# Router logits from the un-normed x with pre-scaled weights, two norms moved behind the expert ranks, and expert numbers read one at a time

### What does this kernel compute?

```python
x = x + g1 * y_lat                                             # end of the mixer
h_lat = modulate(rmsnorm(x, norm_ffn[l]), sh2, sc2)            # h * (1 + scale) + shift
# layer 0 only: the same for the context tokens, with their own shift and scale
f = grouped_moe(h, w_router, router_bias, w_gate, w_up, w_down)

def grouped_moe(h, w_router, router_bias, ...):
    scores = sigmoid(h @ w_router)                             # (tokens, 16)
    sel = scores + router_bias
    ...                                                        # best of 4 groups, two best experts in it
    # every expert: (silu(h @ wg) * (h @ wu)) @ wd, weighted by its gate, summed
```

### Which lines change?

The router's weights are scaled, and multiplied by the shift, on GpSimd ahead of time, from a transposed copy of the modulation read back by SyncE. TensorE transposes x itself, its left half (channels 0 to 511) before the last update of the right half, and multiplies by the scaled weights. One more product gives shift @ W. The vector engine multiplies the logits by the root and adds that row. In the vector engine's order, tiles 0 and 1 of h are built ahead of the routing, tiles 2 and 3 after the ranks are written. SyncE reads an expert's number when a load first needs it. The router weights are loaded in another layout at the start.

```diff
         def route(dve, lk, S, T, norms_left):
...
+            dve.wait_ge(*S.at("lg", 1))
+            lk(dve.tensor_copy(r_bias, bank[4][:, E:3 * E].rearrange("p (t e) -> p t e", t=2)))
+            for j, i in enumerate(T):
+                ins = dve.scalar_tensor_tensor(out=sc[:, j * E:(j + 1) * E], in0=bank[4 + j][:, 0:E],
+                                               scalar=small[:, 12 + j:13 + j], in1=r_bias[:, kind(i), :],
+                                               op0=ALU.mult, op1=ALU.add)
+            ins.then_inc(S["lgd"], 1)
             dve.wait_ge(*S.at("lge", 1))
...
             if S.l == 0:
                 rank_experts(dve, lk)
+            norms_left()
             lk(dve.scalar_tensor_tensor(out=posm, in0=pos, scalar=1.0, in1=mf, op0=ALU.add, op1=ALU.mult))
...
+        def turn_modulation(eng, l):
+            for t in range(2):
+                eng.dma_start(mod_t[:, l, t, :, :].rearrange("p c k -> p (c k)"),
+                              mod_dram[l, 1, t, 0:2 * D].rearrange("(m p) -> p m", p=P),
+                              allow_slow_non_contiguous=True).then_inc(s_modt[l], 16)
...
                         store_modulation(sp, MSETS * DEPTH - 1)
+                        sp.wait_ge(s_mrow_sp, 64 * (MSETS * DEPTH - 1))
+                        for m in range(DEPTH):
+                            turn_modulation(sp, m)
                     wait_block_used(l, at)
...
-                    expert_of = [sp.value_load(ids[0:1, r:r + 1], min_val=0, max_val=E - 1) for r in range(E)]
+                    expert_of = {}
...
+                    if l == 0 and r not in expert_of:
+                        expert_of[r] = sp.value_load(ids[0:1, r:r + 1], min_val=0, max_val=E - 1)
...
-                pe.wait_ge(*S.at("xup", 2 * len(T)))
-                pe.wait_ge(s_wr, 32)
+                def turn_x(j, half):
+                    for k in range(4):
+                        o = (4 * half + k) * P
+                        ins = pe.transpose(bank[j][:, k * P:(k + 1) * P], x[:, T[j], o:o + P], ident)
+                    ins.then_inc(S[f"xt{half}"], 1)
+
+                def router(j, half):
+                    for k in range(4 * half, 4 * half + 4):
+                        ins = pe.matmul(bank[4 + j][:, 0:E], hT[:, k, T[j] * P:(T[j] + 1) * P],
+                                        wr_scaled[:, kind(T[j]), k, :], start=k == 0, stop=k == KD - 1)
+                    return ins
+
+                pe.wait_ge(*S.at("xup", len(T)))
+                for j in range(len(T)):
+                    turn_x(j, 0)
+                pe.wait_ge(*S.at("wrs", 1))
+                pe.wait_ge(*S.at("xup", len(T) + 1))
+                for k in range(KD):
+                    pe.matmul(bank[4][:, E:3 * E].rearrange("p (t e) -> p t e", t=2), ones_t, wr_shifted[:, k, :, :],
+                              start=k == 0, stop=k == KD - 1)
                 for j in range(len(T) + 1):
                     if j < len(T):
-                        transpose_of_h(S, NT, j)
+                        pe.wait_ge(*S.at("xup", len(T) + j + 1))
+                        pe.wait_ge(*S.at("xe0", j + 1))
+                        turn_x(j, 1)
+                        router(j, 0)
                     if j:
-                        i = T[j - 1]
-                        pe.wait_ge(*S.at("hev", 2 * (NT + j)))
-                        ins = product(bank[4][:, (j - 1) * E:j * E], lambda k: hT[:, k, i * P:(i + 1) * P],
-                                      lambda k: wr[:, k, :], KD)
+                        by_act = (len(T) + 1) // 2
+                        pe.wait_ge(*(S.at("xe1a", j) if j <= by_act else S.at("xe1d", j - by_act)))
+                        ins = router(j - 1, 1)
                 ins.then_inc(S["lg"], 1)
...
                 for j, i in enumerate(T):
+                    act.wait_ge(*S.at("xt0", j + 1))
+                    act.copy(hT[:, 0:4, i * P:(i + 1) * P], bank[j][:, :].rearrange("p (k t) -> p k t", k=4)
+                             ).then_inc(S["xe0"], 1)
+                for j, i in enumerate(T):
                     act.wait_ge(*S.at("xup", len(T) + j + 1))
                     squares(S, NT, j, i)
-                for j, i in enumerate(T):
-                    read_out_h(S, NT, j, i)
-                act.wait_ge(*S.at("lg", 1))
-                act.activation(r_sc[:, 0:len(T) * E], bank[4][:, 0:len(T) * E], ACT.Tanh, scale=0.5
-                               ).then_inc(S["lge"], 1)
+                    if j < (len(T) + 1) // 2:
+                        act.wait_ge(*S.at("xt1", j + 1))
+                        act.copy(hT[:, 4:8, i * P:(i + 1) * P], bank[j][:, :].rearrange("p (k t) -> p k t", k=4)
+                                 ).then_inc(S["xe1a"], 1)
+                act.wait_ge(*S.at("lgd", 1))
+                act.activation(r_sc[:, 0:len(T) * E], r_sc[:, 0:len(T) * E], ACT.Tanh, scale=0.5).then_inc(S["lge"], 1)
...
                 update(1)
+                for j in range((len(T) + 1) // 2, len(T)):
+                    dve.wait_ge(*S.at("xt1", j + 1))
+                    dve.tensor_copy(hT[:, 4:8, T[j] * P:(T[j] + 1) * P],
+                                    bank[j][:, :].rearrange("p (k t) -> p k t", k=4)).then_inc(S["xe1d"], 1)
                 norm_variance(S, len(T), NT)
                 norm_ready(S, NT)
-                for j, i in enumerate(T):
-                    norm_tile(S, NT, j, i)
-                route(dve, lk, S, T)
+                for j in range(2):
+                    norm_tile(S, NT, j, T[j])
+
+                def norms_left():
+
+                    for j in range(2, len(T)):
+                        norm_tile(S, NT, j, T[j])
+
+                route(dve, lk, S, T, norms_left)
...
-            pool.dma_start(wr[:, :, :], a["w_router"].rearrange("(p k) e -> p k e", p=P)).then_inc(s_wr, 16)
+            pool.dma_start(wr[:, :, :], a["w_router"].rearrange("(k p) e -> p k e", p=P)).then_inc(s_wr, 16)
...
                 load_shifts(l, 1)
+                pool.memset(ones_t, 1.0)
+                pool.wait_ge(s_wr, 32)
+                pool.wait_ge(s_modt[l], 32)
+                for t in range(2):
+                    shift, scale = (mod_t[:, l, t, c, :].unsqueeze(2).to_broadcast([P, KD, E]) for c in range(2))
+                    pool.tensor_tensor(wr_shifted[:, :, t, :], wr[:, :, :], shift, ALU.mult)
+                    ins = pool.tensor_tensor(wr_scaled[:, t, :, :], wr[:, :, :], scale, ALU.mult)
+                ins.then_inc(S["wrs"], 1)
```

More of the change, by code:

```diff
@@ L244, in trunk @@
         wr = sb("wr", [P, KD, E])
+        mod_t = sb("mod_turned", [P, DEPTH, 2, 2, KD])
+        wr_scaled = rt[:, 1024:1024 + 2 * KD * E].rearrange("p (t k e) -> p t k e", t=2, k=KD)
+        wr_shifted = lora[:, 0:2 * KD * E].rearrange("p (k t e) -> p k t e", k=KD, t=2)
+        ones_t = lora[:, 2 * KD * E:2 * KD * E + P]
         rbias = sb("rbias", [P, E])
@@ L258, in trunk @@
         s_ids = sem("experts_ranked")
+        s_modt = [sem(f"mod_turned_in_{l}") for l in range(DEPTH)]
         p_full = [sem(f"expert_w_full{s}") for s in range(SLOTS)]
@@ L272, in trunk @@
         counts = dict(
-            modn=32, modg=32, ss=2 * NT, var=2, rstd=2, h=2 * NT, tr=4 * NT, hev=4 * NT, lorain=64, pev=3 * NT,
+            modn=32, modg=32, ss=2 * NT, var=2, rstd=2, h=2 * NT, tr=2 * NT, hev=2 * NT, wrs=1, xt0=NT, xe0=NT, xt1=NT, xe1a=(NT + 1) // 2, xe1d=NT // 2, lgd=1, lorain=64, pev=3 * NT,
             rz=1, rcv=1, rcr=1, rcn=NT, ct=NT, cte=NT, turn=16, wq=1, eo=16, eoa=16, eod=12,
@@ L503, in trunk, with route @@
         r_wm = rcol(1508, 2 * NT).rearrange("p (c i) -> p c i", c=2)
-        def route(dve, lk, S, T):
+        def route(dve, lk, S, T, norms_left):
             n = len(T)
@@ L658, in trunk @@
         r_len = rcol(860, E)
+        r_bias = rcol(1280, 2 * E).rearrange("p (t e) -> p t e", t=2)
         r_key, r_rank, r_base, r_cap = (rcol(o, E) for o in (944, 960, 976, 880))
@@ L997, in of_tile, with transpose_of_h @@
                 return lambda k, i: v[:, k, i * P:(i + 1) * P]
[L999 to L1002, removed]
+            def transpose_of_h(S, j):
+                pe.wait_ge(*S.at("h", j + 1))
+                if j >= 2:
+                    pe.wait_ge(*S.at("hev", 2 * (j - 1)))
                 for k in range(KD):
-                    h = dealt(htok[j % 2], k, KD) if base else htok[j % 2][:, k * P:(k + 1) * P]
-                    ins = pe.transpose(bank[2 * (j % 2) + k // 4][:, (k % 4) * P:(k % 4 + 1) * P], h, ident)
+                    ins = pe.transpose(bank[2 * (j % 2) + k // 4][:, (k % 4) * P:(k % 4 + 1) * P],
+                                       htok[j % 2][:, k * P:(k + 1) * P], ident)
                     if k % 4 == 3:
@@ L1031, in _ @@
                 for j in range(NT):
-                    transpose_of_h(S, 0, j)
+                    transpose_of_h(S, j)
                 pe.wait_ge(*S.at("sl", in_split(NT - 1) + 1))
@@ L1348, in squares, with read_out_h @@
```

(10 more changed lines are left out.)

### Where does the old version spend its time?

One profiled execution on the slowest core, in us unless ns is written; L12 is line 12 of the kernel. 1 busy time (PEld: TensorE's weight loads), 2 busy tenths in 40 slices (PEclk: granted clock), 3 DMA queues, 4 the chain that ended last, 5 costly groups with the idle time before them and its releaser, 6 DMA issues. The chain is left out here.

```text
span 1472.7 us, 14465 instructions
## 1 busy us (share of the span) xinstructions
PE 1144.8 (78%) x5687; PEld 686.2 (47%) x5687; DVE 503.5 (34%) x1074; ACT 369.1 (25%) x784; POOL 146.3 (10%) x235
## 2 busy tenths in 40 slices
PE   3399889949997961999898935978798749777881
PEld 0286444538886851443333414745586623233330
DVE  0425654343334345211011036475455431000002
ACT  1233444433223220010001024445444301000001
POOL 2111122210000000010000020212100000000001
PEclk8599999979999955999999976989899869889996
DMA  9522477761311015999999961410146449999992
GB/s 341 174 93 90 190 283 277 302 253 58 115 58 57 0 58 204 427 425 427 426 428 427 407 217 38 150 58 2 57 172 235 193 170 423 428 429 427 427 405 101
DMA packets 58012, 347.95 MB, mean 236 GB/s; under 512 B 4736, under 2 KB 6800, under 8 KB 38480
## 3 DMA queue, kind: packets, MB, share of 16 engines
q1 hardware_dynamic: 46032, 300.39, 50.8%
q0 software_dynamic: 11616, 45.50, 8.1%
q10 hardware_dynamic: 288, 1.05, 0.2%
HBM read 332.66 MB, written 14.25 MB: 236 GB/s over the span
## 5 line engine op out<-in xcount | busy, mean ns | idle before, releaser
L1281 PE MATMUL bank<-wslot,arena 128*64 128x512 f32 (+1 forms) x672 | 267.5, 621 | 26.2 <-DMA hT<-in_w_expert_down 6.0
L991 PE MATMUL bank<-rounded 128*128 128x512 f32 (+2 forms) x560 | 214.3, 383 | 39.3 <-DVE rounded L1594 35.1
L992 PE MATMUL bank<-rounded 128*128 128x512 f32 (+2 forms) x560 | 212.9, 380 | 0.0
L993 PE MATMUL bank<-rounded 128*128 128x512 f32 (+2 forms) x560 | 212.9, 380 | 0.0
L1281 PE MATMUL bank<-arena 128*64 128x512 f32 (+1 forms) x416 | 196.1, 627 | 10.8 <-DMA wslot<-in_w_expert_up 4.5
L1594 DVE TENSOR_TENSOR rounded<-wslot,rounded 128x512 fp32r<-128x512 f32 (+1 forms) x176 | 114.7, 660 | 203.0 <-ACT rounded L1343 203.0
L1343 ACT CAST rounded<-wslot 128x512 fp32r<-128x512 f32 (+1 forms) x176 | 103.8, 595 | 243.5 <-PE bank L993 220.4
L1281 PEld LDWEIGHTS bank<-wslot,arena 128*64 128x64 f32 (+1 forms) x672 | 88.1, 152 | 134.8 <-issue 127.2
L991 PEld LDWEIGHTS bank<-rounded 128*128 128x128 f32 x560 | 108.2, 193 | 61.9 <-POOLq L319 18.3
L992 PEld LDWEIGHTS bank<-rounded 128*128 128x128 f32 x560 | 108.2, 193 | 19.5
L993 PEld LDWEIGHTS bank<-rounded 128*128 128x128 f32 x560 | 107.8, 193 | 19.6
(11 more groups left out here) (226 smaller groups left out, 1222.0 us busy)
## 6 DMA issues: line engine op xcount, KB each, us to landing
wslot<-in_w_mod SPq DMA_DIRECT2D x24, 2048.0 KB, 8.5
wslot<-in_w_expert_gate SPq DMA_DIRECT2D x15, 2048.0 KB, 23.6
wslot<-in_w_expert_down SPq DMA_DIRECT2D x14, 2048.0 KB, 26.4
wslot<-in_w_expert_up SPq DMA_DIRECT2D x13, 2048.0 KB, 24.7
wslot<-in_w_in SPq DMA_DIRECT2D x12, 2048.0 KB, 8.7
arena<-in_w_expert_gate SPq DMA_DIRECT2D x9, 2048.0 KB, 25.9
arena<-in_w_expert_up SPq DMA_DIRECT2D x9, 2048.0 KB, 25.3
arena<-in_w_expert_down SPq DMA_DIRECT2D x8, 2048.0 KB, 25.2
```

Of the source, the lines that this page charges most:

```text
L991: pe.matmul(dst, hi(k, i), w_hi[:, 0:n], start=k == 0, stop=False)
L992: pe.matmul(dst, lo(k, i), w_hi[:, 0:n], start=False, stop=False)
L993: ins = pe.matmul(dst, hi(k, i), w_lo[:, 0:n], start=False, stop=k == kn - 1)
L1281: ins = pe.matmul(dst[rows, :], lhs[:, k, rows], rhs(w[half][0]), start=first, stop=last)
```

### How long did it take before?

| what | value |
|---|---|
| time, median of 3 runs (lowest to highest) | 1471.06 us (1462.34 to 1473.37) |
| the profiled execution: time / span | 1474.32 us / 1472.7 us |
| mean granted TensorE clock | 0.883 |
| busy, share of the span | PE 78%, VectorE 34%, ScalarE 25%, GpSimd 10% |
| read from HBM | 332.66 MB |
| expert loads, from issue to landing (median) | 23 to 27 us for 2 MB |

### Faster or slower?

Faster: a run takes 0.93% less time than it did.

The changed kernel took 1458.1 us (median of 6, 1456.01 to 1460.14) against 1473.38 us of the kernel before in the same comparison: ratio 0.9907, 95% interval 0.9882 to 0.9933. In a later comparison, again of 6 runs, it was 0.9900 (0.9871 to 0.9929). By the first ratio it is 13.7 us faster (10 to 17 by the interval); the two medians lie 15.3 us apart.

What follows compares the result with a forecast made beforehand. The prediction took both expert stages to be bound by the memory's rate; 13.5 us from layer 0 and 4 us from layer 1 sum to 17.5 us, to 1453.5, taken as 1454 us, 8 in 10 between 1445 and 1465.

Steps and rivals of the forecast that it cites:

- Both expert stages run at the memory's rate, so earlier loading is the gain: Expert stages of both layers: weights load at 425 to 429 GB/s, TensorE waits; the change pays by moving steady loading forward.
- Fifteen of the sixteen reads, 8.6 us: Layer 0, before the first expert load: sixteen number reads take 9.2 us; only one remains ahead, saving 8.6 us.
- Logits 9 us earlier in layer 0: Layer 0 router: with x transposed before the last update ends, the tanh of the logits comes near 540.5, 9 us earlier.
- The first expert product only 4 us earlier, as two norms stand ahead of the lists: Layer 0: two norms (5 us) between ranks and lists; first expert product near 583 instead of 586.79, slot freed near 589.
- Seven loads last 34 us, then loading stalls some 3 us: Layer 0: seven 2 MB loads at 427 GB/s end about 587; loading stalls some 3 us; the layer gains 13.5 us.
- Layer 1: 4 us: Layer 1: first free slot paces the stage; tanh moves from 1180.13 to about 1176, all behind it 4 us earlier.
- Strongest way to be slower, the 4-byte read-back on SyncE's queue: Modulation read back in 8192 4-byte pieces ahead of mixer weights; if x slipped 25 us, the time would be about 1479.

### Why was the prediction right, and where it was not?

The main cause of the 13.7 us (ratio 0.9907 of 1473.38 us) is that the steady loading of expert weights starts earlier, by two parts of the change: reading expert numbers as needed, worth 8.5 us when added alone to the kernel before (0.9942 of 1471.46 us), and the router product from x, worth 6.9 us alone (0.9953). The third part, two norms behind the ranks, shows no gain: with it taken back the kernel took 1456.8 us against 1458.1 and 1459.2 with it. The forecast was 1454 us, from a sum of 17.5 us; 1458.1 lies in its range of 1445 to 1465. But it gave the greatest chance, 0.66, to over 1% faster, and 0.93% was measured.

- "Both expert stages run at the memory's rate, so earlier loading is the gain": right. From the first load to the next layer's first load of mixer weights, the six profiles whose first slot came free within 36.4 us of the first load show 255 to 258 us, whether the first load came 32.7 or 46.7 us after the last update of x; in layer 1 it took 200.1 to 200.2 us from the first freed slot to the last load in all eight.
- "Fifteen of the sixteen reads, 8.6 us": right. From the written expert numbers to the first load it went from 9.2 to 1.0 us, 8.2 less.
- "Logits 9 us earlier in layer 0": too little, by an amount that differs from one execution to the next. In four profiles with this router and two norms ahead of it the tanh came 13.4, 13.4, 15.3 and 16.4 us after the last update of x, which is 13.0 to 10.0 us less than the 26.4 of the kernel before. And the same router as before, in the kernel where only the reads were changed, took 20.6 us. The forecast priced transposes and products at rows taken at half clock. But TensorE starts on x within 0.3 us of its last output product, and four transposes took 0.64 us there, against 1.09 us after the clock fell. The stretches from 518 to 530 us of the kernel before, and then after, show it (third column from the end: granted clock; second column: busy TensorE, with its products in brackets):

```profile
518.00:522.00 4.00, 0.00 (x0) 0.00 (x0) 3.90 (x7) 2.53 (x5) 0.00 (x0) 1.00 0.00 0
522.00:526.00 4.00, 0.00 (x0) 0.00 (x0) 1.51 (x4) 2.07 (x4) 1.04 (x1) 0.59 0.00 0
526.00:530.00 4.00, 1.51 (x7) 1.54 (x8) 3.93 (x4) 0.38 (x1) 0.59 (x1) 0.50 0.08 32
```
```profile
518.00:522.00 4.00, 4.00 (x39) 4.00 (x38) 3.41 (x6) 3.52 (x8) 0.00 (x0) 1.00 0.02 4
522.00:526.00 4.00, 4.00 (x31) 4.00 (x31) 0.69 (x1) 2.44 (x5) 0.00 (x0) 0.78 0.00 0
526.00:530.00 4.00, 4.00 (x21) 4.00 (x20) 1.73 (x3) 0.00 (x0) 1.04 (x1) 0.50 0.00 0
```

  Before, TensorE stood still from 517.6 to 528.5 and came back at half clock (0.50 of 2.4 GHz, the 1.2 GHz level). After, it worked through, at full clock until about 524. The Trainium skill, "TensorE: Matmul & The Clock Gate", "Part 1: The HAM clock gate", says that the gate has two states and chooses by how busy the array has lately been; the rows agree as to the idle stretch, but the clock also fell to 0.50 here while TensorE was busy with small products for all of the 12 us.
- "The first expert product only 4 us earlier, as two norms stand ahead of the lists": the number was right (4.3 us) by luck, as two errors met in it. The lists came 8.1 us earlier, since the logits did. The rest was lost to a collision that the forecast did not have: the stores of h for tiles 2 and 3 are issued 1.8 and 4.2 us after the first expert load, and the last lands in 14.6 us, where stores of h ahead of the loads take 2.9 to 3.8. The gather of h rows needs them and starts 4.2 us after the lists, where it was 0.3 before. Holding the loads back until the stores had landed removed that wait (0.3 us again), and the kernel took 1456.8 us beside 1459.2 in the same job, although its first load came 9.2 us later.
- The Trainium skill, "DMA: Bandwidth & Descriptors", "Queues, rings and completion order", says that each transfer engine takes turns between its queues packet by packet. An estimate by that rule: from 520 to 600 us the profile counts 864 packets for 3.15 MB on the queue of the stores and gathers (3.6 KB each) and 1181 for 17.25 MB on that of the loads (14.6 KB), a fifth of 427 GB/s for the stores, 12 us for the 1.05 MB of two tiles. From 548.9 on, and with the 2.9 us of a store without loads, that would be a landing near 564; the trace has 565.9 and agrees to within 2 us.
- "Seven loads last 34 us, then loading stalls some 3 us": the mechanism was right, the sizes were off. The seven loads took 41.3 us from the first issue until their data were in, and the first slot was freed 9.4 us (before) and 10.2 us (after) behind the start of the first expert product, where the forecast allowed 6. Transfers stood still for about 4 us, and the stage from the first load on grew by 7.6 us, from 257.7 to 265.3. From 588 to 600 us the trace has a mean of 227 GB/s, 5.6 us of loading less than at 427: the 4 us, and then the first loads into freed slots, which came 6.2 us apart where one takes 4.9, with nothing queued behind. Another 2.5 us, an estimate from 1.05 MB at 427 GB/s, are the two stores of h that now fall into the stage. First load 21.1 us earlier instead of 17, 7.6 instead of 3 given back: the two misses nearly cancel, which is luck, and layer 0 gained 13.6 us, where 13.5 was forecast.
- "Layer 1: 4 us": the logits came 6.2 us earlier, with TensorE again at 1.00 on x where it had been at 0.50 on h, and the first slot 5.0 us earlier. The missing 1.2 us lies in the first unit's products, 9.8 us to the freed slot instead of 8.5, as the clock rose later among them. The kernel with only the reads changed has 10.1 us there, so this is not shown to be the change's doing.
- Not forecast: from the last expert load to the first output store it took 5.1 us more in the profile, of which 1.7 us lie in the last products. Their stretches in the kernel before, and then after:

```profile
1430.00:1440.00 10.00, 8.01 (x40) 3.29 (x38) 0.69 (x1) 1.17 (x2) 0.54 (x1) 1.00 0.38 159
```
```profile
1410.00:1420.00 10.00, 8.01 (x32) 3.06 (x29) 0.69 (x1) 1.17 (x2) 0.54 (x1) 0.83 0.39 159
```

  The clock was at 0.75 from 1416 to 1421 us there; in the kernel with only the reads changed it was at 0.70 in the same products, so this part is not shown to come from the change. 3.1 us more lie in front of the final variance, a vector-engine instruction of 128x2 elements that waited for "issue". The row in the kernel before, and after:

```profile
1463.94 0.17 DVE L1954 TENSOR_SCALAR small<-small 128x2 f32<-128x2 f32 x1 [2.42 <-ACTq L319]
```
```profile
1448.68 0.17 DVE L2017 TENSOR_SCALAR small<-small 128x2 f32<-128x2 f32 x1 [5.57 <-issue]
```

  All six profiles with the router product from x have 5.2 to 5.8 us there, both profiles without it 2.4. The same six get about 1.9 us back behind the first output store: 4.5 to 4.6 us to the end of the span instead of 6.4 and 6.7, with the output stores landed in 2.7 us at most, where 4.6 and 4.9 were seen before. What in the program makes either so was not tried.
- "Strongest way to be slower, the 4-byte read-back on SyncE's queue": it did not come. The row of its four transfers, in the kernel after:

```profile
308.98 7.06 SPq L903 DMA_DIRECT2D mod_turned<-mod_rows  x4
```

  It took 7.1 us of issuing (308.98 to 316.04) and put the next mixer load 9.4 us later, but the one after it was issued at 342.52 (343.87 before). The slack took it all.

In sum, the pair of profiles has 13.6 us from layer 0 and 5.0 from layer 1, less 5.1 ahead of the first output store, and 1.9 behind it: 15.4 us. With 1.7 us from the two mixers, in which the forecast had no gain, these are, but for rounding, the 17.2 us between the spans; the medians lie 15.3 us apart, and the ratio gives 13.7. The forecast had 13.5 and 4, 17.5 together. The step that it lacked is what comes behind the last expert load, 3.2 us net in this pair. The rest, up to 2 us, is within the spread of the runs: the interval reaches from 10 to 17 us. How much of the 13.7 us a different granted clock adds or takes was not separated; the parts that were tested alone carry the same doubt.

### What carries over to other kernels?

When a stage runs at the memory's rate behind N buffers, write down two times: the first load and the first freed buffer. Moving the first load forward pays only until N loads fit between them; after that, work on the path to the first freed buffer. And before loads are started earlier, look for small stores on that path which would then share the transfer engines with them: issue those first. Here a first load that waited for them, and came 9.2 us later, cost nothing (1456.8 us beside 1459.2). And compare a profile with a second one of the same kernel before a difference of a few microseconds is put down to the change.

### What did the runs show of the hardware?

- A 0.5 MB store took 2.9 to 3.8 us in layer 0 with no loads beside it, and 11.0 and 14.6 us when 2 MB loads had been issued on another queue 1.8 and 4.2 us before it.
- The granted clock in a stretch of small products is not the same in each execution: the unchanged router of layer 0 ran at 0.50 throughout in one profile and at up to 1.00 in another, 5.8 us from the last update to the tanh. The kernel before ranged from 1462.35 to 1478.31 us over 25 runs. The four below 1465 us had a mean granted clock of 0.890 to 0.896, the seven above 1475 us 0.880 to 0.887; which of the two follows from the other was not tried. The changed kernel's first six runs had 0.884 to 0.891.
- Reading one number from memory on chip into a register of SyncE cost 0.55 us (8.2 us for the fifteen left out); in the changed kernel with sixteen reads put back, where the vector engine builds h meanwhile, the sixteen and the first issue took 10.3 us instead of 9.2. And four transfers of 2048 pieces of 4 bytes took 7.1 us to issue.
